# Tokens turned as they land, their root applied behind the products; two queues reordered

## The chip, the cores and the metric

The kernel runs on the 8 cores of one Trainium2 chip, each core with a program of its own and no exchange between them. The metric is the device time in microseconds of the slowest core; a kernel is timed in several runs. In the texts TensorE (PE, and PEld for its weight loads), VectorE (DVE), ScalarE (ACT), GpSimd (POOL) and SyncE (SP) are the engines of a core; SyncE only issues transfers here.

## The reference

A decoder block on 512 tokens of 1024 channels, in float32:

```python
h = rmsnorm(x, g_mix)                    # x / sqrt(mean(x*x) + eps) * g_mix
q, k, v, u, gate_a, gate_s = split(h @ w_in)
attn = diff_attention(q, k, v, ...)      # 8 heads, two softmaxes each: p1 - lam * p2, relative-position bias, causal
y = s5_ssm(u, ...)                       # 32 groups x 64 complex states, scanned over the tokens
z = gelu(y) @ w_glu;  ssm = z_val * sigmoid(z_gate)
x = x + (sigmoid(gate_a) * attn + sigmoid(gate_s) * ssm) @ w_out
x = x + square(relu(rmsnorm(x, g_mlp) @ w1)) @ w2
return rmsnorm(x, g_final)
```

The root of rmsnorm is one number per token. A product of the unscaled, gained tokens with a weight gives rows (or columns) that can be multiplied by that number afterwards.

## The kernel before

Each core computes 64 of the 512 output rows. Its tokens are shifted so that its own 64 are the last of 512 (zeros ahead of them, masked keys), so that all cores run one program. All keys and the state inputs are computed for all 512 tokens, queries and gates for the own 64.

**Weights as units.** All weights are cut into 124 units of 128 rows by 1024 numbers (512 KB). SyncE issues their transfers in the order of use. Units 0 to 35 go through a ring of 8 places (raw); unit u waits until unit u-8 was used (unit_used). Units 36 to 123 ("late") go to places that free up over the kernel: free room, the tables of the state part when these are done, the ring, the token tile itself. Each such place has its wait in load_unit (L343 to L379): two places wait for states_done, others for y_mm, for z_mm (the value-mixing products), for unit_used.

**The front.** Four tiles of 128 tokens land (L332). ScalarE squares each (L482) and takes its root (L486), VectorE inverts it (L763) and scales the tile (L765), TensorE turns it (L1173, eight transposes into eight banks), and ScalarE and VectorE evict the turned banks with the gain g_mix (L505, L769) into hT. Ahead of that TensorE turns the identity 40 times (L1164).

**The blocks.** For 12 units TensorE computes the state inputs u (u_unit: L1188, L1191, four weight units, one at a time) and the queries (own_unit, L1213) in turn, and the bias row (L1232). Then come eight heads. In each: keys of one head for all tokens (L1244), the turn of the previous head's weights (L1269), a part of the state work, two gate units (L1213), and the scores (L1257). VectorE and ScalarE work beside it: key copy to SBUF (copy_k, ScalarE, L540), maximum (pre, L852), exponential (L544), the combine table (post, L861 and L865), and on VectorE the tables of the state part (grow_tables, L889 to L907, and weigh_windows up to L937), the window sums, the scan (L1014), the turning back (turn_states_back, L1020 to L1027). readout (L1331) multiplies the states with C. GpSimd adds the mask to each head's bias (L449) and splits the low halves of the tokens (L461); first_wT_lo (L1049) and late_wT_lo (L1054) make the low halves of the softmax weights.

**Behind the heads.** The GLU units, eight value-mixing products z_tile (L1157 to L1159), the values (L1367), the output projection and the MLP (L1384, L1213).

What sets the order is the order of the code on each engine; every engine waits for semaphores in that order.

## Time and profile before

| | us |
|---|---|
| median of 3 runs | 276.51 (275.36 to 279.3) |
| the profiled execution, its own time | 276.51 |
| its span on the slowest core (core 7) | 274.6 |
| its spans on the other cores | 268.1 to 270.7 |
| TensorE busy, core 7 | 258.5 (94%) |
| VectorE busy, core 7 | 122.0 (44%) |
| ScalarE busy, core 7 | 64.9 (24%) |
| transferred, core 7 | 72.02 MB, mean 262 GB/s |

The page describes core 7. A timeline row gives the start in us from the span's start, the time the row covers, the engine, the source line, the operation, what is written and what is read; rows of equal instructions that follow each other are merged (xN).

### The profile page before, as it was taken

What the parts mean: (1) busy time and instruction counts of PE and PEld (TensorE: products, weight loads), DVE (VectorE), ACT (ScalarE), POOL (GpSimd) and SP (SyncE); (2) the same over time, 40 slices, a digit from 0 to 9 for tenths busy, and PEclk for the clock granted to TensorE, in tenths of its full rate; (3) what the DMA queues carried; (4) which work ended last, traced back from release to release, by engine and by line L of the source; (5) the groups of instructions that cost most, each with busy time, mean ns of one, the idle gap of its engine ahead of it and who ended that gap; (6) DMA issues with size and microseconds to landing.
All of it is one profiled execution on the core that took longest, in us unless ns stands there. A gap on an engine that the chain in (4) does not pass through costs nothing.

```text
span 274.6 us, 4146 instructions; the slowest of 8 cores (268.1 to 274.6 us)
## 1 busy us (share of the span) xinstructions
PE 258.5 (94%) x1610; PEld 144.4 (53%) x1610; DVE 122.0 (44%) x306; ACT 64.9 (24%) x133; POOL 28.2 (10%) x35
## 2 busy tenths in 40 slices
PE   7687899999999999999999999999899999999972
PEld 7542244445668465455464568789456565433210
DVE  0667999980200898898946531111212122200001
ACT  4872000142721112342064331121221110000002
POOL 7000000001001101034607000000000000000000
PEclk9999599999999999999999999999999999999999
DMA  5998999859996347685779999924999999999991
GB/s 117 345 166 181 339 336 338 281 142 300 295 318 242 115 155 202 178 295 195 239 207 326 314 335 329 355 88 128 288 323 330 323 356 347 340 302 328 325 323 44
DMA packets 22347, 72.02 MB, mean 262 GB/s; under 512 B 3096, under 2 KB 3352, under 8 KB 22328
## 3 DMA queue, kind: packets, MB, share of 16 engines
q1 hardware_dynamic: 21696, 70.82, 80.9%
q10 hardware_dynamic: 632, 0.94, 1.5%
q8 instruction: 13, 0.21, 0.3%
q14 instruction: 6, 0.05, 0.1%
HBM read 70.83 MB, written 0.92 MB: 261 GB/s over the span
## 4 chain that ended last, share of the span: by engine, by line
PE 57%; DMA 34%; SPq 6%; issue 1%; ACT 1%; DVE 0%
PE ps L1244 20%; PE ps L1213 10%; DMA raw<-units 7%; PE ps L1188 6%; DMA late_bbd<-units 5%; DMA late_whi<-units 5%; DMA late_zt<-units 5%; DMA late_pk<-units 5%; DMA late_free<-units 5%; DMA late_lam<-units 4%; PE ps L1257 3%; PE ps L1157 3%; PE ps L1159 3%; PE ps L1158 3%; PE ps L1191 3%; PE ps L1269 3%
## 5 line engine op out<-in xcount | busy, mean ns | idle before, releaser
L1244 PE MATMUL ps<-hT,raw 128*128 128x512 f32 x128 | 56.3, 593 | 0.0
L1244 PEld LDWEIGHTS ps<-hT,raw 128*128 128x128 f32 x128 | 24.2, 190 | 30.5 <-issue 30.5
L1213 PE MATMUL ps<-raw,hT 128*64 128x256 f32 x192 | 24.7, 397 | 2.6 <-DMA raw<-units 2.6
L449 POOL TENSOR_TENSOR bias<-bias,mask 128x512 f32<-128x512 f32 x8 | 11.8, 1476 | 122.7 <-DMA bias<-frow_dram 122.7
L1188 PE MATMUL ps<-raw,hT 128*128 128x512 f32 x48 | 21.7, 601 | 0.0
L1213 PEld LDWEIGHTS ps<-raw,hT 128*64 128x64 f32 x192 | 12.8, 140 | 11.6 <-issue 3.2
L852 DVE CUSTOM_DVE_ANT_0 Pm<-ps,bias 128x512 f32<-128x512 f32 x8 | 5.5, 685 | 27.3 <-PE ps L1257 27.3
L511 ACT ACTIVATE tmp<-ps 128x256 f32<-128x256 f32 x12 | 4.5, 386 | 49.4 <-PE ps L1213 45.4
L1188 PEld LDWEIGHTS ps<-raw,hT 128*128 128x128 f32 x48 | 8.8, 190 | 13.6 <-issue 12.8
L1134 DVE SCALAR_TENSOR_TENSOR fr<-ps,x_rs 128x256 f32<-128x256 f32 x8 | 3.4, 425 | 23.8 <-PE ps L1222 23.8
L1145 DVE TENSOR_TENSOR result<-ps,gfin 128x512 f32<-128x512 f32 x1 | 0.7, 692 | 29.8 <-ACT x_sq L702 29.8
L540 ACT ACTIVATE kT<-ps 128x512 f32<-128x512 f32 x8 | 4.8, 598 | 36.5 <-PE ps L1244 36.5
L1157 PE MATMUL ps<-wT_hi,xh_hi 128*128 128x512 f32 x32 | 13.0, 406 | 0.0
L1159 PE MATMUL ps<-wT_hi,xh_lo 128*128 128x512 f32 x32 | 12.5, 390 | 0.0
L1158 PE MATMUL ps<-wT_lo,xh_hi 128*128 128x512 f32 x32 | 12.5, 389 | 0.0
L1097 DVE TENSOR_SCALAR ZT<-ps,cols 128x512 f32<-128x512 f32 x4 | 3.0, 750 | 20.2 <-PE ps L1159 20.2
L544 ACT ACTIVATE Pm<-Pm,mx 128x512 f32<-128x512 f32 x8 | 5.8, 720 | 25.4 <-DVE mx L856 25.4
L461 POOL TENSOR_TENSOR xh_lo<-xh,xh_hi 128x1024 fp32r<-128x1024 f32 x4 | 11.3, 2834 | 0.0
L1164 PE MATMUL ps<-ident 128*128 128x128 f32 x56 | 9.2, 337 | 1.8 <-POOL ident L436 1.8
L1269 PEld LDWEIGHTS ps<-combine,Pm 128*128 128x128 f32 x64 | 8.3, 191 | 3.7 <-issue 3.1
L1164 PEld LDWEIGHTS ps<-ident 128*128 128x128 f32 x56 | 8.6, 180 | 2.6 <-POOL ident L436 1.8
L1191 PE MATMUL ps<-raw,hT 128*64 128x512 f32 x32 | 9.4, 715 | 0.4 <-DMA raw<-units 0.3
(301 smaller groups left out, 405.6 us busy)
## 6 DMA issues: line engine op xcount, KB each, us to landing
raw<-units SPq DMA_DIRECT2D x36, 512.0 KB, 10.2
late_free<-units SPq DMA_DIRECT2D x26, 512.0 KB, 12.5
late_raw<-units SPq DMA_DIRECT2D x16, 512.0 KB, 11.5
late_lam<-units SPq DMA_DIRECT2D x8, 512.0 KB, 10.3
late_xh<-units SPq DMA_DIRECT2D x8, 512.0 KB, 9.5
xh<-x SPq DMA_DIRECT2D x4, 512.0 KB, 8.3
bias<-frow_dram SPq DMA_DIRECT2D x32, 64.0 KB, 3.1
late_e<-units SPq DMA_DIRECT2D x4, 512.0 KB, 9.3
```

Source lines behind the costliest of these rows:

```text
L449: nc.gpsimd.tensor_tensor(bias[:, h % 2, :], bias[:, h % 2, :], mask[:, :], ALU.add).then_inc(bias_masked, 1)
L461: TT(xh_lo[:, :, t, :], xh[:, :, t, :], xh_hi[:, t, :].bitcast(F32).rearrange("p (h c) -> p h c", h=2), ALU.subtract).then_inc(xh_lo_done, 1)
L1157: MM(dst, a_hi, b_hi, start=start, stop=False)
L1158: MM(dst, a_hi, b_lo, start=False, stop=False)
L1159: return MM(dst, a_lo, b_hi, start=False, stop=stop)
L1164: nc.tensor.transpose(ps[:, 1, 0:P], ident[:, :], ident[:, :])
L1188: mm = MM(ps[:, B_SSM + t, :], hT[:, k, WIN * t - OWN:WIN * t + OWN], w_in, start=(k == 0), stop=(k == KT - 1))
L1191: MM(ps[OWN * e:OWN * e + OWN, B_SSM, :], hT[:, k, first:first + OWN], w_in, start=(k == 0), stop=(k == KT - 1), tile_position=(0, OWN * e))
L1213: mm = MM(ps[OWN * e:OWN * e + OWN, group_bank(g), 0:256].rearrange("p (n v) -> p n v", v=P), rows[:, k, :], columns[:, :, e, :], start=(i ...
L1244: mm = MM(ps[:, B_K, :], raw_of(u)[:, c], hT[:, k, :], start=(k == 0), stop=(k == KT - 1))
L1257: MM(ps[:, B_ATT, :], q_diag[:, h, :], kT[:, :], start=True, stop=True).then_inc(score_ready, 1)
L1269: mm = MM(turned_w(h)[:, t, :], Pm[:, P * t:P * t + P], combine[:, :], start=True, stop=True)
```

## The change

- Tokens are turned as they land, unscaled: TensorE waits for the tile's landing alone. Two warm transposes stand between tiles, and 28 instead of 40 ahead of the first.
- ScalarE squares tiles 0 and 1 ahead of the eviction of the turned tokens and tiles 2 and 3 behind it, with one root for all four.
- VectorE inverts the four roots at once and makes four diagonal matrices of them; a product with ones spreads them over a row of 512 on all partitions (norm_rows, behind own unit 2, waits for the bias row's copies), two small products give them shifted by 64 tokens for the state inputs. VectorE copies the results.
- The root is then applied where products are evicted: state inputs, queries and gates on ScalarE by a per-partition scale, keys on VectorE by the row (copy_k moves from ScalarE to VectorE).
- The tiles themselves are scaled by VectorE behind weigh_windows, since the value mixing reads them.
- VectorE's state work is cut into new pieces: add_parts, end_start_state, add_own, the two scans and add_states stand between key copies and softmaxes. readout moves behind head 6's gate units; set_ga ahead of head 7's maximum; first_wT_lo and late_wT_lo of head 6 behind head 7's softmax. GELU moves behind head 6's exponential.
- Queues: the tokens stay first on SyncE's queue, in rows of 4 KB instead of two halves of 2 KB; rates, scale columns and lambdas go on ScalarE's. Behind units 0 and 1 stand only the bias table and its one-hot rows; the state parameters follow unit 3, mask and sub gain unit 11, the own tokens stand behind late unit 27.

The tile xh loses its layout in halves, and a late unit that lands in it is written by a rearranged transfer of the same bytes.

```diff
-WARM_START, WARM_OUT, WARM_H2 = 40, 6, 10
+WARM_START, WARM_X, WARM_OUT, WARM_H2 = 28, 2, 6, 10
...
-            sp.dma_start(xh[:, :, t, :], x[P * t:P * t + P, :].rearrange("p (h c) -> p h c", h=2)).then_inc(x_in[t], 16)
...
+            sp.dma_start(xh[:, t, :], x[P * t:P * t + P, :]).then_inc(x_in[t], 16)
+
+        def load_rows():
+            for src, dst in ((rel_bias, rb[:, :]), (onehot, oneh[:, :])):
+                sp.dma_start(dst, src).then_inc(rel_in, 16)
+
+        def load_bc():
+            sp.dma_start(b_nat[:, :, :, :], ssm_bc[:, 0:2]).then_inc(bc_in, 16)
+            sp.dma_start(c_nat[:, :, :, :], ssm_bc[:, 2:4]).then_inc(bc_in, 16)
+
+        def load_masks():
+            sp.dma_start(mask[:, :], bass.AP(key_mask.tensor, 0, [[0, P], [1, SEQ]])).then_inc(mask_in, 16)
+            sp.dma_start(gsub[:, :], bass.AP(sub_gain.tensor, 0, [[0, P], [1, V_DIM]])).then_inc(gsub_in, 16)
+
+        def load_x_own():
+            for e in range(2):
+                sp.dma_start(x_own[OWN * e:OWN * e + OWN, :], x[SEQ - OWN:, 512 * e:512 * e + 512]).then_inc(x_own_in, 16)
 
...
         for u in range(U_LATE):
             load_unit(u)
             if u == 1:
-                load_params()
+                load_rows()
+            if u == 3:
+                load_bc()
+            if u == 11:
+                load_masks()
...
+            if n == L_QD - 1:
+                sp.wait_ge(k_copied, N_HEADS)
+                load_x_own()
...
+                               (cols_of, cols[:, :], cols_in),
...
-        for t in range(TOK):
+        for t in (0, 1):
             square_x(t)
-            root_x(t)
-
         act.wait_ge(cols_in, 16)
         for k in range(0, KT, 2):
             act.wait_ge(turned, k + 1)
             nc.scalar.activation(hT[:, k, :], ps[:, turn_bank(k), :], COPY, scale=g1_col[:, k:k + 1]).then_inc(hT_act, 1)
-
-        def evac(i, src):
+        for t in (2, 3):
+            square_x(t)
+        root_x()
...
+            nc.scalar.activation(u_own[:, :], ps[0:OWN, B_SSM, :], COPY, scale=rstd_u[0:OWN, 0:1]).then_inc(u_copied, 1)
...
+                nc.scalar.activation(u_sb[:, w, :], ps[:, B_SSM + w, :], COPY, scale=rstd_u[:, w:w + 1]).then_inc(u_copied, 1)
...
+            if u == K_UNIT[7]:
+                gelu_y()
+                nc.scalar.activation(own_ms[:, 3:4], eps_t[:, :], ACT.Exp).then_inc(table_loaded, 1)
...
-        for t in range(TOK):
-            dve.wait_ge(x_rt, t + 1)
-            nc.vector.reciprocal(rstd[:, t:t + 1], ms[:, 1, t:t + 1]).then_inc(x_rstd, 1)
-            dve.wait_ge(x_rstd, t + 1)
-            TS(xh[:, :, t, :], xh[:, :, t, :], rstd[:, t:t + 1], None, ALU.mult).then_inc(x_scaled, 1)
...
+        dve.wait_ge(x_rt, 1)
+        nc.vector.reciprocal(rstd[:, 1:TOK + 1], ms[:, 1, :]).then_inc(x_rstd, 1)
+        dve.wait_ge(x_rstd, 1)
+        nc.vector.tensor_copy(rstd[:, 0:1], rstd[:, TOK:TOK + 1]).then_inc(x_diag, 1)
+        for t in range(TOK):
+            TS(diag[:, t, :], ident[:, :], rstd[:, t + 1:t + 2], None, ALU.mult).then_inc(x_diag, 1)
...
+        dve.wait_ge(rows_mm, 2)
+        TS(rstd_row[:, :], ps[:, 2, :], 1.0, None, ALU.mult).then_inc(rows_set, 1)
+        TS(rstd_u[:, :], ps[:, 3, 256:256 + TOK], 1.0, None, ALU.mult).then_inc(rows_set, 1)
+        dve.wait_ge(rows_set, 2)
+        for rows, src in ((slice(0, OWN), rstd_u[0:OWN, 0:1]), (slice(OWN, P), rstd[OWN:P, TOK:TOK + 1])):
+            TS(rstd_o[rows, 0:1], src, 1.0, None, ALU.mult).then_inc(rows_set, 1)
+        dve.wait_ge(rows_set, 4)
+        TS(rstd_o[:, 1:2], rstd_o[:, 0:1], 0.5, None, ALU.mult).then_inc(rows_set, 1)
...
+        def copy_k(h):
+
+            dve.wait_ge(unit_used, K_UNIT[h] + 1)
+            if h:
+                dve.wait_ge(score_ready, h)
+            TT(kT[:, :], ps[:, B_K, :], rstd_row[:, :], ALU.mult).then_inc(k_copied, 1)
...
+        dve.wait_ge(turned, KT)
+        for t in range(TOK):
+            TS(xh[:, t, :], xh[:, t, :], rstd[:, t + 1:t + 2], None, ALU.mult).then_inc(x_scaled, 1)
+        copy_k(0)
...
         for h in range(1, N_HEADS - 1):
+            copy_k(h)
+            if h == 2:
+                add_parts()
+            elif h == 3:
+                end_start_state()
+            elif h == 4:
+                add_own()
+            elif h == 5:
+                scan_own(1)
+            elif h == 6:
+                add_states()
             pre(h)
             post(h)
             if h == 1:
                 read_drive()
+            elif h == 2:
                 sum_windows()
-            elif h == 2:
                 start_state()
+            elif h == 3:
                 read_own()
-            elif h == 3:
-                scan_own()
             elif h == 4:
+                scan_own(0)
+            elif h == 5:
                 turn_states_back()
-            elif h == 5:
+            elif h == 6:
                 add_skip()
-                set_ga()
-            elif h == 6:
-                first_wT_lo()
-                late_wT_lo(FIRST)
-
+
+        copy_k(N_HEADS - 1)
+        set_ga()
         pre(N_HEADS - 1)
         post(N_HEADS - 1)
+        first_wT_lo()
+        late_wT_lo(FIRST)
         late_wT_lo(N_HEADS - 1)
         dve.wait_ge(drained_act, G_GS + 2)
...
-            pe.wait_ge(x_scaled, t + 1)
+            if t:
+                keep_warm(WARM_X, t)
+            pe.wait_ge(x_in[t], 16)
             for k in range(KT):
-                mm = nc.tensor.transpose(ps[:, turn_bank(k), P * t:P * t + P], xh[:, k // 4, t, P * (k % 4):P * (k % 4) + P], ident[:, :])
+                mm = nc.tensor.transpose(ps[:, turn_bank(k), P * t:P * t + P], xh[:, t, P * k:P * k + P], ident[:, :])
                 if t == TOK - 1:
...
+        def norm_rows():
+
+            pe.wait_ge(frow_out, 2)
+            pe.wait_ge(x_diag, TOK + 1)
+            MM(ps[:, 2, :], ones[:, :], diag[:, :, :].rearrange("p t c -> p (t c)"), start=True, stop=True).then_inc(rows_mm, 1)
+            for e in range(2):
+                mm = MM(ps[OWN * e:OWN * e + OWN, 3, 256:256 + TOK], ident[:, OWN * (1 - e):OWN * (1 - e) + OWN], rstd[:, e:e + TOK],
+                        start=True, stop=True, tile_position=(0, OWN * e))
+            mm.then_inc(rows_mm, 1)
...
+            if u == 2:
+                norm_rows()
...
-            elif h == 6:
-                readout()
...
+            elif h == 6:
+                readout()
```

How the order moves at three places, read from the programs (engine order only, no time). First VectorE around the first key copy, before: the window weights (win_w) end and the maximum of head 0 follows.

```order
L936 TENSOR_TENSOR win_w<-pwt 128x16 [waits prep]
L937 TENSOR_TENSOR win_w<-pwt 128x16
L852 ISA Pm,mx<-ps,bias 128x512 [waits bias_masked,score_ready,prep]
L852 ISA mx 128x1
L856 TENSOR_SCALAR mx<-mx 128x1 [waits score_read]
L861 RECIPROCAL sums<-sums 128x1 [waits exp_done]
```

After, the same place: the four tiles are scaled and head 0's keys (kT) are copied in between.

```order
L971 TENSOR_TENSOR win_w<-pwt 128x16
L977 TENSOR_SCALAR xh<-xh,rstd 128x1024 [waits turned,prep]
L977 TENSOR_SCALAR xh<-xh,rstd 128x1024 x3
L879 TENSOR_TENSOR kT<-ps,rstd_row 128x512 [waits unit_used]
L887 ISA Pm,mx<-ps,bias 128x512 [waits bias_masked,score_ready]
L887 ISA mx 128x1
```

The scores of head 0, for which TensorE needs that copy, now stand behind five more operations of VectorE than they had ahead of them. Second, VectorE from head 5's softmax to head 6's, before (rt holds the states):

```order
L865 TENSOR_SCALAR combine<-lam_ident,sums 128x64 [waits rinv_ready]
L1020 TENSOR_TENSOR rt<-rt,E_96 128x1024 [waits scanned]
L1021 TENSOR_TENSOR rt<-rt,E_96 128x1024
L1023 TENSOR_TENSOR rt<-rt,E_96 128x1024 [waits prep]
L1024 TENSOR_TENSOR rt<-rt,E_96 128x1024
L1025 TENSOR_TENSOR rt<-rt 128x1024
L1027 TENSOR_TENSOR rt<-rt 128x1024 [waits prep]
L852 ISA Pm,mx<-ps,bias 128x512 [waits wT_ready,bias_masked,score_ready]
```

After: the key copy of head 6 stands ahead of the two sums that the readout waits for.

```order
L900 TENSOR_SCALAR combine<-lam_ident,sums 128x64 [waits rinv_ready]
L1067 TENSOR_TENSOR rt<-rt,E_98 128x1024 [waits scanned]
L1068 TENSOR_TENSOR rt<-rt,E_98 128x1024
L1070 TENSOR_TENSOR rt<-rt,E_98 128x1024 [waits prep]
L1071 TENSOR_TENSOR rt<-rt,E_98 128x1024
L879 TENSOR_TENSOR kT<-ps,rstd_row 128x512 [waits score_ready,unit_used]
L1076 TENSOR_TENSOR rt<-rt 128x1024 [waits prep]
L1078 TENSOR_TENSOR rt<-rt 128x1024 [waits prep]
L887 ISA Pm,mx<-ps,bias 128x512 [waits wT_ready,bias_masked,score_ready]
```

The sums moved behind a wait for TensorE's keys of head 6 (unit_used). Third, TensorE in front of the second block of state inputs, after; before, the row of L1308 and the one above it were not there:

```order
L1280 MATMUL ps<-raw,hT 64x256 [waits early_in2]
L1280 MATMUL ps<-raw,hT 64x256 x3
L1306 MATMUL ps<-diag,ones 128x512 [waits x_diag,frow_out]
L1308 MATMUL ps<-rstd,ident 64x4 x2
L1258 MATMUL ps<-raw,hT 64x512 [waits hT_dve,hT_act,early_in3]
L1258 MATMUL ps<-raw,hT 64x512
```

The new product waits for x_diag (VectorE's diagonals) and frow_out (its copies of the bias row), and the block of state inputs stands behind it.

## Rows read from the trace of the kernel before

**Rows 1.** Spans of the cores and their mean granted clock.

```profile
core 0: 270.4 us, clock 0.991
...
core 7: 274.6 us, clock 0.985
```

**Rows 2.** Core 7, chain of waits that ended last: start, us, what.

```profile
12.61 17.95 DMA raw<-units
...
186.72 0.24 PE ps L1159
```

**Rows 3.** Core 0, timeline of TensorE, last value-mixing product: start, us, engine, line.

```profile
182.49 0.39 PE L1159 MATMUL ps<-wT_hi,xh_lo 128*128 128x512 f32 x1
```

**Rows 4.** Core 7, a window: busy PE, PEld, DVE, ACT, POOL, clock, DMA, GB/s.

```profile
180.00:190.00 10.00, 10.00 (x89) 8.56 (x89) 1.50 (x2) 0.69 (x1) 0.00 (x0) 1.00 0.06 17
```

**Rows 5.** Core 7, waits of TensorE: us in total, times, longest.

```profile
PE ps L1213 <- DMA raw<-units: 2.6, 1, 2.6
```

**Rows 6.** The page, core 7: granted clock in tenths, 40 slices of 6.9 us.

```profile
PEclk9999599999999999999999999999999999999999
```

**Rows 7.** Core 0, landing of the four token tiles, then of unit 0.

```profile
DMA to landing us min/median/max: 7.7/9.8/11.5
...
DMA to landing us min/median/max: 10.5/10.5/10.5
```

**Rows 8.** Core 0, timeline of the start.

```profile
14.27 1.06 ACT L482 ACTIVATE junk<-xh 128x1024 f32<-128x1024 f32 x1 [0.21 <-DMA xh<-x]
...
15.98 0.75 DVE L765 TENSOR_SCALAR xh<-xh,rstd 128x1024 f32<-128x1024 f32 x1
17.22 2.42 ACT L505 ACTIVATE hT<-ps,cols 128x512 f32<-128x512 f32 x4 [1.47 <-PE ps L1173]
...
18.05 1.94 PE L1191 MATMUL ps<-raw,hT 128*64 128x512 f32 x8 [0.17 <-ACT hT L505]
...
22.91 0.18 DVE L777 TENSOR_TENSOR prm<-prm 128x16 f32<-128x16 f32 x1 [2.18 <-ACT prm L611]
```

**Rows 9.** Core 0, timeline of the bias row's copies up to the first scores.

```profile
26.54 0.68 DVE L814 TENSOR_SCALAR frow<-ps 8x512 f32<-8x512 f32 x1 [0.49 <-PE ps L1233]
27.15 0.27 DVE L815 TENSOR_SCALAR frow<-ps 8x128 f32<-8x128 f32 x1
...
28.21 1.89 PE L1191 MATMUL ps<-raw,hT 128*64 128x512 f32 x8
...
63.67 0.17 DVE L937 TENSOR_TENSOR win_w<-pwt 128x16 f32<-128x16 f32 x1
...
67.58 1.02 PE L1257 MATMUL ps<-kT,q_diag 128*128 128x512 f32 x2
```

**Rows 10.** Core 0, timeline of head 6: VectorE, GpSimd, TensorE.

```profile
121.38 1.22 DVE L1020 TENSOR_TENSOR rt<-rt,E 128x1024 f32<-128x1024 f32 x1
...
124.91 2.29 DVE L1024 TENSOR_TENSOR rt<-rt,E 128x1024 f32<-128x1024 f32 x1
...
126.08 6.62 POOL L461 TENSOR_TENSOR xh_lo<-xh,xh_hi 128x1024 fp32r<-128x1024 f32 x2
128.09 1.13 PE L1257 MATMUL ps<-kT,q_diag 128*128 128x512 f32 x2
...
130.42 3.37 DVE L1027 TENSOR_TENSOR rt<-rt 128x1024 f32<-128x1024 f32 x1
...
137.00 1.17 PE L1331 MATMUL ps<-rt,cbd 128*32 128x64 f32 x64
138.11 1.95 PE L1213 MATMUL ps<-raw,hT 128*64 128x256 f32 x16
```

**Rows 11.** Core 0, timeline of head 7: VectorE and TensorE.

```profile
144.48 3.95 DVE L1049 TENSOR_TENSOR wT_lo<-wT,wT_hi 128x1536 fp32r<-128x1536 f32 x1
...
152.89 0.26 DVE L865 TENSOR_SCALAR combine<-lam_ident,sums 128x64 f32<-128x64 f32 x1
...
153.55 1.11 PE L1269 MATMUL ps<-combine,Pm 128*128 128x64 f32 x8
```

More of the change, by code:

```diff
@@ L153, in build @@
     hT = sb("hT", [P, KT, SEQ])
-    xh = sb("xh", [P, 2, TOK, D_MODEL // 2])
+    xh = sb("xh", [P, TOK, D_MODEL])
     bias = sb("bias", [P, 2, SEQ])
@@ L178, in late_places @@
         t = sb(f"late_{name}", [P, places, 1024], offset=offset)
-        return [t[:, i, :] for i in range(places)]
-    free_p, bbd_p, bbT_p, bb_p, decay_p, e1_p, lam_p, cbd_p, raw_p, qd_p, pk_p, xh_p, xhi_p, whi_p, zt_p = (
+        return [t[:, i, :].rearrange("p (h c) -> p h c", h=2) for i in range(places)]
+    free_p, bbd_p, bbT_p, bb_p, decay_p, e1_p, lam_p, cbd_p, raw_p, qd_p, pk_p, xhi_p, whi_p, zt_p = (
         late_places(name, places, at[first] + skip) for name, first, skip, places in
@@ L202, in build @@
     c_nat = sb("c_nat", [P, 2, PAIRS, SSM_GROUP], offset=at["u_own"])
+    x_own = sb("x_own", [P, 512], offset=at["rstd_row"])
+    junk2 = sb("junk2", [P, 1024], offset=at["wT"] + 4096)
+    diag = sb("diag", [P, TOK, P], offset=at["kT"])
     em = sb("em", [P, 2, 1024], offset=at["lam_T"] + 8192)
@@ L286, in raw_of @@
     def raw_of(u):
-        return raw[:, u % RING, :] if u < U_LATE else late[LATE_ORDER[u - U_LATE]]
+        return raw[:, u % RING, :].rearrange("p (h c) -> p h c", h=2) if u < U_LATE else late[LATE_ORDER[u - U_LATE]]
     def hT_ready(eng, k):
@@ L378, in load_unit @@
                 sp.wait_ge(unit_used, U_OUT)
-            sp.dma_start(late[place], units[u]).then_inc(late_in[n % LATE_FLIGHTS], 16)
+            dst, src = late[place], units[u]
+            if place in range(L_XH, L_XHI):
+                src = src.rearrange("p (h c) -> p h c", h=2)
+            else:
+                dst = dst.rearrange("p h c -> p (h c)")
+            sp.dma_start(dst, src).then_inc(late_in[n % LATE_FLIGHTS], 16)
         def load_bias(h):
@@ L733, in _ @@
         link(TT(row(TH), row(A_IM), row(DT), ALU.mult))
-        dve.wait_ge(lam_in, 16)
-        for j in range(2):
-            link(TT(lamv[:, j, 0, :], lamv[:, j, 0, :], lamv[:, j, 1, :], ALU.mult))
         settle()
-        for j in range(2):
-            nc.vector.tensor_reduce(nlam[:, j:j + 1], lamv[:, j, 0, :], mybir.AxisListType.X, ALU.add).then_inc(lam_dots, 1)
         BIG = 1.5 * 2.0 ** 23
@@ L758, in _ @@
         STT(out=row(ABS), in0=row(RED), scalar=-1.0, in1=row(RED), op0=ALU.mult, op1=ALU.max).then_inc(args_ready, 1)
-        for t in range(TOK):
-            dve.wait_ge(x_rt, t + 1)
-            nc.vector.reciprocal(rstd[:, t:t + 1], ms[:, 1, t:t + 1]).then_inc(x_rstd, 1)
-            dve.wait_ge(x_rstd, t + 1)
-            TS(xh[:, :, t, :], xh[:, :, t, :], rstd[:, t:t + 1], None, ALU.mult).then_inc(x_scaled, 1)
+        dve.wait_ge(lam_in, 16)
+        for j in range(2):
+            link(TT(lamv[:, j, 0, :], lamv[:, j, 0, :], lamv[:, j, 1, :], ALU.mult))
+        settle()
+        for j in range(2):
+            nc.vector.tensor_reduce(nlam[:, j:j + 1], lamv[:, j, 0, :], mybir.AxisListType.X, ALU.add).then_inc(lam_dots, 1)
         dve.wait_ge(cols_in, 16)
@@ L1038, in set_ga @@
         def set_ga():
+            dve.wait_ge(gsub_in, 16)
+            TS(gsub[:, :], gsub[:, :], (1.0 - LAM_INIT) * 0.5, None, ALU.mult).then_inc(gsub_ready, 1)
             dve.wait_ge(gsub_ready, 1)
@@ L1240, in keys @@
             else:
-                pe.wait_ge(frow_out, 2)
+                pe.wait_ge(rows_set, 2)
             for k in range(KT):
-                c = slice(P * k, P * k + P)
-                mm = MM(ps[:, B_K, :], raw_of(u)[:, c], hT[:, k, :], start=(k == 0), stop=(k == KT - 1))
+                c = slice(P * (k % 4), P * (k % 4) + P)
+                mm = MM(ps[:, B_K, :], raw_of(u)[:, k // 4, c], hT[:, k, :], start=(k == 0), stop=(k == KT - 1))
             mm.then_inc(unit_used, 1)
```

87 lines of the change are left out of this document (38 added, 49 removed).

## The prediction, made blind

> **What bounds the kernel now.** I read the spans of the cores first, then who waits on TensorE, the chain of waits, and the engines' timelines from front to back.
>
> The spans [rows 1] say which core is timed: core 7 took 274.6 us, core 0 took 270.4. The profiled execution is the one timed at 276.51 us, the median of the three runs, so 1.9 us lie around the span. The chain of core 7 [rows 2] has three stretches. A weight unit that SyncE issued at 12.61 landed 17.95 us later, at 30.6; from there one matmul follows the other until the last value-mixing product ends at 186.96; the rest is weights. On core 0 that last product begins at 182.49 [rows 3] and ends near 182.7. From there to the end it is 87.6 us on core 7 and 87.7 us on core 0, so this tail is one length. It is paid by transfers: the places of the next units come free only with that last product, and the transfer engines were busy for a share of 0.06 in the ten us around it [rows 4]. So **a microsecond gained or lost before that product is one at the end**, as long as the earlier units have landed by then.
>
> Before it TensorE is the bound and nearly never waits. On core 7 it waited 2.6 us for a unit [rows 5]; behind that the page's clock line [rows 6] has one slice of 6.9 us at half speed (the 1.2 GHz level). That stall and the halved clock are why core 7 is 4 us behind core 0. On core 0 the chain starts differently: the last token tile starts its squares at 14.27, is scaled until 16.73, ScalarE begins the eviction of the turned tiles at 17.22, products start at 18.05 [rows 8].
>
> **The change, part by part, on core 0** (the pattern of six other cores, which have no stall).
>
> *Start of the products.* A tile need no longer be squared, rooted and scaled before it is turned. From the last tile's landing at 14.25 (the square at 14.27 had waited for it) to the eviction it now takes the 0.5 us that lay between the scaling's end and the eviction [rows 8]. Evictions thus run from 14.75 to 17.2 instead of 17.22 to 19.64. But the first unit landed 10.5 us after its issue at 5.6, at 16.2 [rows 7], so products begin there, not at 15.6: **1.85 us earlier** than 18.05.
>
> *ScalarE behind it.* Two squares (1.06 us and a 0.19 us read each, 2.5) and one root (0.3) now stand behind the evictions: they end at 20.0. The stretch with two table loads from the evictions' end to VectorE's first product with the sines (19.64 to 22.91, 3.27 us [rows 8]) follows unchanged: 23.2, **0.3 us later** than before. VectorE's diagonal (four scalings of 128 columns and a reciprocal, about 1 us) fits into the idle time ahead of it.
>
> *A new wait.* The rows of roots need a product (norm_rows) that stands in front of the second weight block and waits for the copies of the bias row. These [rows 9] began at 26.54 after 0.49 us idle for TensorE; now TensorE is early, so they end at 27.42+0.3-0.49=27.2. TensorE arrives at 16.2+(28.21-18.05)=26.4 and **waits 0.9 us**; the new products cost about 0.65 (one of 512 columns, 0.47 by the four pairs of half height in the 1.89 us at 28.21, and two tiny ones). The second block starts at 27.95 for 28.21: of the 1.85 us, 0.25 are left.
>
> *VectorE's chain.* It gets, behind the bias row, the wait for these products (0.75 us) and five copies of roots (1.35: one of 512 columns like the 0.68 us row [rows 9], the others 0.16 with their gaps); gsub (0.15) leaves. It starts the state tables at 29.2 instead of 27.45 and ends the window weights at 63.84+1.75=65.6. Then four tiles are scaled (0.75 each, 0.67 in a row: 2.7) and the first key copy, now its own, costs 0.7: 69.0. In the old kernel ScalarE did it, and the first scores started at 67.58 [rows 9]. TensorE arrives at 67.35 and **waits 1.7 us**: the first scores stand at 69.05, **1.45 us later than before**. Whatever the start gains is swallowed here, since both engines hang on the same landing.
>
> *Heads 1 to 5.* The key copies (0.65 each) and the state work stand between scores, split in new places. Counted forward with the old durations, each copy ends before TensorE reaches the scores; nearest is head 3, whose copy I put at 107.6 for 108.3 (estimates). No term, offset stays +1.45.
>
> *Head 6.* The readout has moved behind the two gate units, so TensorE arrives at 137.0+1.88+1.45=140.3 (it stood at 137.00, and the gate units after it take 1.88 [rows 10]). VectorE: scores of head 5 end near 128.09+1.17+1.45=130.7, softmax 2.1, four turning products (1.22 each, 4.67 together when undisturbed, from the row at 121.38) to 137.5, key copy 0.65, two sums 2.4: 140.55. That alone is 0.25 us of wait. But in the old trace this work was stretched: GpSimd's two splits ran from 126.08 for 6.62 us, and VectorE's rows beneath read 2.29 and twice 3.37 instead of 1.22, 5.4 us more [rows 10]. Now the splits begin near 127.3 and meet a scan and a softmax first; I put 1.5 us of stretch on the products, between 0 and 5.4. **Wait 1.75 us** (0.25 to 5.6).
>
> By the Trainium skill (SBUF, section on the two separate sides) a VectorE operation with two SBUF inputs and a GpSimd operation that reads SBUF exclude each other for a whole instruction. Two splits at about 2.3 us undisturbed would by it hold VectorE 4.6 us at most, in place of 5.4.
>
> *Head 7.* The low halves of six heads' weights (first_wT_lo) and of head 6 moved behind head 7's softmax, and TensorE's turn of head 7 waits for them. Before, it began 0.4 us after the softmax's last row (152.89+0.26 to 153.55 [rows 11]). Now 1536 columns come between: 3.95 us in the old row, beneath GpSimd; by 1.15 us per 1024 columns 1.7 when alone, and 0.42 for head 6. GpSimd's last splits should have ended (about 155.1 for 156.3), so 1.7. **Wait 1.7 us** (to 4.0).
>
> *Queues.* Scale columns on ScalarE's queue take one issue off SyncE's, behind the tokens either way. Own tokens, mask, sub gain and state parameters leave the front: by their shapes 1.2 MB ahead of unit 2 on every core. On core 7 these are what stood between the landings of units 1 and 2, so its stall goes and it becomes an ordinary core. The mask now stands ahead of unit 12, and the bias of head 7 behind two units that wait for the states; by counting issues forward I put 3 and 4 us of slack on them (estimates). Token tiles now travel in rows of 4 KB, not two of 2 KB; they landed 7.7 to 11.5 us after their issue [rows 7]. No row prices this: 0 if the chip's memory sets it, 3 us if the slow first microseconds do. Between the ends, the last tile landed 1.9 us before unit 0, both as fast as the queue gets, so only the first microseconds can improve, and I take **1.0 us earlier**, and it shifts everything, since all the chain hangs on the landing.
>
> **Sum.** Core 0: 270.4+1.45+1.75+1.7=275.3; less 1.0 gives 274.3, with 1.9 around it **276.2 us**, against 276.51 measured. The stall of core 7 (4 us) pays for three new waits of TensorE.
>
> **Rivals.** *Early tiles, no handover missed (0.33).* Tiles land up to 3 us earlier and the stretch stays at 0: 276.2-2.0-1.5=272.7. If VectorE instead always finishes before TensorE arrives, 270.4-1.85-1.0+1.9 gives 269.5. For it: the key copies leave a ScalarE queue and states are spread evenly. Against: 1.7 us at the first scores is plain addition. *Half clock (0.15), the slower side.* If the stretch stays at 5.4 us, TensorE idles 5.6 us ahead of the readout. On core 7 the idle 2.6 us were followed by 6.9 us at half speed, 3.4 us lost. 276.2+3.9+3.4=283.5. It decides where a single wait comes near to 2.6 us; the three of the forecast stay under 1.8. *The stall only moves (0.08).* The mask still travels slowly and unit 12 is late past its 3 us: 279 to 281. The forecast itself, 274 to 279, has 0.44.
>
> **Numbers.** 2%, about what a measurement of this kernel can tell from no change, is 5.5 us: below 271.0 is faster, above 282.0 slower. Half of the first rival lies below 271.0, with little from elsewhere: 0.18. Of half clock most and a bit of the stall lie above: 0.13. The rest is 0.69. The range 269.5 to 282.0 leaves out about 0.07 and 0.13.
>
> **What would show it.** In the profile of the changed kernel: products starting within 0.5 us of unit 0's landing; idle TensorE of about 0.9 us ahead of norm_rows, 1.7 ahead of the first scores and released by VectorE's key copy, 1 to 2 ahead of the readout, 1.7 ahead of the last turn, released by wT_lo; no wait for a unit near 26; a tail of 87.6 us. First scores later than 70 or earlier than 67 would break the chain from the landing; a tail over 90 us would mean that units had not landed in time.

## The result, and the profile after

The changed kernel takes **283.3 us** (median of 4 runs, 282.9 to 285.0) against 276.0 (4 runs, 275.4 to 279.3): a ratio of **1.030, 95% interval 1.025 to 1.035** (the two medians alone give 1.027). It is slower, and 1.3 us above the upper end of the predicted range.

In the experiments the kernel before was timed beside each kernel; ratios are to those runs. Some executions had the cores of a die at a lower clock throughout and are left out, which leaves one execution of e3, two of e9, and of e8 only cores 0 to 3 of the profiled one.

Spans of the cores and their granted clock (profiled execution, timed at 283.3):

```profile
core 0: 278.5 us, clock 0.989
core 1: 276.6 us, clock 0.982
core 2: 274.0 us, clock 0.996
core 3: 279.3 us, clock 0.979
core 4: 281.5 us, clock 0.977
core 5: 276.8 us, clock 0.981
core 6: 277.4 us, clock 0.981
core 7: 279.5 us, clock 0.983
```

No core stands out as core 7 did in [rows 1] (3.9 us behind the next; here 2.0). The loss is on all of them: the mean over the cores is 278.0, before it was 270.3. So the question is not what one core met, but what all have in common. The waits of TensorE on core 0 (us in total, times, longest) name it:

```profile
PE ps L1346 <- DVE wT_lo L1107: 3.3, 1, 3.3
PE ps L1334 <- DVE kT L879: 1.8, 1, 1.8
PE ps L1306 <- DVE frow L838: 0.8, 1, 0.8
PE ps L1408 <- DVE rt L1078: 0.3, 1, 0.3
```

Four waits on VectorE that the kernel before did not have. The page of core 4 (granted clock in tenths, 40 slices of 7.0 us) shows a second thing; its low slices 23 and 24 lie behind the first of these waits:

```profile
PEclk9989999999999999999999869999999999999998
```

The windows of core 4 over this place (TensorE, its weight loads, VectorE, ScalarE, GpSimd busy; clock; transfer share; GB/s):

```profile
158.00:160.00 2.00, 0.52 (x3) 0.55 (x4) 1.33 (x2) 0.00 (x0) 0.00 (x0) 0.90 0.98 295
160.00:162.00 2.00, 2.00 (x11) 1.66 (x12) 0.23 (x1) 0.64 (x2) 0.00 (x0) 0.50 1.01 264
162.00:164.00 2.00, 2.00 (x12) 1.08 (x10) 0.96 (x3) 0.01 (x1) 0.00 (x0) 0.50 0.99 360
164.00:166.00 2.00, 2.00 (x13) 1.05 (x10) 0.42 (x1) 0.00 (x0) 0.00 (x0) 0.50 1.05 326
```

TensorE is idle for most of two microseconds, then fully busy at 0.50, the 1.2 GHz level, for six.

I cut the spans of all cores at the start of five matmuls that both kernels have: the first of the first scores, the last of head 7's scores, the last of the last turn (head 7's weights), the first of the value mixing, the last of the values. Lengths in us, each the mean over the eight cores of one profiled execution (e1 to e7 are the experiments below):

| stage | before | after | e1 | e2 | e6 | e3 | e4 | e7 |
|---|---|---|---|---|---|---|---|---|
| start to the first scores | 67.3 | 68.6 | 68.4 | 68.6 | 68.7 | 66.8 | 68.5 | 66.5 |
| to head 7's scores | 82.6 | 83.1 | 83.1 | 83.1 | 83.1 | 83.1 | 83.1 | 83.2 |
| to the last turn of weights | 4.1 | 7.6 | 5.8 | 5.8 | 7.8 | 7.6 | 4.1 | 4.2 |
| to the first value mixing | 5.5 | 7.5 | 6.4 | 6.4 | 5.5 | 6.9 | 5.5 | 5.5 |
| to the last values | 31.2 | 31.2 | 31.2 | 31.2 | 31.2 | 31.2 | 31.2 | 31.2 |
| rest | 79.5 | 80.0 | 79.1 | 79.6 | 79.9 | 80.0 | 79.4 | 79.4 |
| span, mean of the cores | 270.3 | 278.0 | 274.0 | 274.7 | 276.3 | 275.6 | 271.9 | 270.0 |

Of the 7.7 us, 3.5 are in front of the last turn, 2.0 right behind it, 1.3 ahead of the first scores (1.9 beside the seven cores before that had no stall), 0.5 between the first scores and head 7's, most of it at head 6, and 0.5 in the rest, whose cause is open. The long wait at head 7, on core 0 (VectorE, GpSimd, TensorE; start, us):

```profile
149.29 4.68 POOL L486 TENSOR_TENSOR xh_lo<-xh,xh_hi 128x1024 fp32r<-128x1024 f32 x2
...
149.87 0.69 DVE L879 TENSOR_TENSOR kT<-ps,rstd_row 128x512 f32<-128x512 f32 x1 [3.88 <-PE ps L1321]
150.48 1.24 DVE L1092 TENSOR_SCALAR gsub<-gsub 128x128 f32<-128x128 f32 x1
151.76 2.75 DVE L1096 SCALAR_TENSOR_TENSOR ga<-ga,gsub 128x512 f32<-128x512 f32 x1
154.44 0.68 DVE L887 CUSTOM_DVE_ANT_0 Pm<-ps,bias 128x512 f32<-128x512 f32 x1
...
156.56 1.75 DVE L1102 TENSOR_TENSOR wT_lo<-wT,wT_hi 128x1536 fp32r<-128x1536 f32 x1
...
158.79 1.21 PE L1346 MATMUL ps<-combine,Pm 128*128 128x64 f32 x8 [3.31 <-DVE wT_lo L1107]
```

Answering to [rows 11]: the subtraction alone costs 1.75 as predicted (3.95 had been its length beside GpSimd). But the gate's scaling, two rows that take 0.22 and 0.69 us where GpSimd is quiet (experiment e2), takes 4.0 from start to end beside GpSimd's last two splits. It stands *ahead* of head 7's softmax, whose scores had begun at 151.62 and are read only at 154.44. In the kernel before, the same scaling and the same splits did not meet (core 0):

```profile
134.72 1.84 SPq L389 DMA_DIRECT2D bias<-frow_dram  x4
...
139.00 0.68 DVE L1043 SCALAR_TENSOR_TENSOR ga<-ga,gsub 128x512 f32<-128x512 f32 x1
...
142.15 4.66 POOL L461 TENSOR_TENSOR xh_lo<-xh,xh_hi 128x1024 fp32r<-128x1024 f32 x2
```

And GpSimd is late because SyncE is: the bias of head 7, which GpSimd must mask first, was issued at 134.72 before, and now at 141.62, behind two units whose places wait for the last of VectorE's new state pieces:

```profile
131.63 1.72 SPq L397 DMA_DIRECT2D late_raw<-units  x2
140.76 0.80 SPq L397 DMA_DIRECT2D late_e<-units  x2
141.62 2.60 SPq L407 DMA_DIRECT2D bias<-frow_dram  x4
```

So the cut of the state work into pieces moved its end back (from 133.8 to 140.7), that moved a transfer, that moved GpSimd, and GpSimd met VectorE's moved gate scaling. The last link is tested below; the ones ahead of it are read from the trace alone.

### The profile page after: what moved, and what is told of

Read it like the earlier page. It is cut to its first block, busy times and chain, and to the rows that moved or that the text cites. A ratio compares the mean times of both kernels' runs of the same rounds, so it can differ in the third digit from the quotient of the medians.

```text
span 281.5 us, 4158 instructions; the slowest of 8 cores (274.0 to 281.5 us)
## 1 busy us (share of the span) xinstructions
PE 261.0 (93%) x1610; PEld 146.2 (52%) x1610; DVE 120.6 (43%) x321; ACT 60.2 (21%) x122; POOL 27.6 (10%) x35
## 4 chain that ended last, share of the span: by engine, by line
PE 38%; DMA 32%; DVE 19%; ACT 4%; issue 3%; SPq 2%; ACTq 0%; DVEq 0%
PE ps L1321 15%; PE ps L1280 6%; DMA late_bbd<-units 5%; DMA late_free<-units 5%; DMA late_pk<-units 5%; DMA xh<-x 5%; DMA late_zt<-units 5%; DMA late_whi<-units 4%; DMA late_lam<-units 4%; PE ps L1334 3%; PE ps L1222 3%; PE ps L1224 3%; PE ps L1223 3%; PE ps L1346 2%; SPq L397 2%
## 5 line engine op out<-in xcount | busy, mean ns | idle before, releaser
L1280 PE MATMUL ps<-raw,hT 128*64 128x256 f32 x192 | 23.6, 386 | 0.0
L474 POOL TENSOR_TENSOR bias<-bias,mask 128x512 f32<-128x512 f32 x8 | 10.7, 1334 | 129.1 <-DMA bias<-frow_dram 129.1
L1346 PEld LDWEIGHTS ps<-combine,Pm 128*128 128x128 f32 x64 | 9.0, 206 | 6.3 <-issue 6.3
L1346 PE MATMUL ps<-combine,Pm 128*128 128x64 f32 x64 | 8.8, 286 | 2.5 <-DVE wT_lo L1107 2.5
L1334 PE MATMUL ps<-kT,q_diag 128*128 128x512 f32 x16 | 9.0, 644 | 1.7 <-DVE kT L879 1.7
L879 DVE TENSOR_TENSOR kT<-ps,rstd_row 128x512 f32<-128x512 f32 x8 | 5.5, 690 | 11.1 <-PE ps L1321 11.0
L537 ACT ACTIVATE tmp<-ps 128x256 f32<-128x256 f32 x10 | 3.7, 383 | 29.9 <-PE ps L1280 25.8
## 6 DMA issues: line engine op xcount, KB each, us to landing
late_lam<-units SPq DMA_DIRECT2D x8, 512.0 KB, 11.6
```

The costliest lines, as they stand in the source:

```text
L474: nc.gpsimd.tensor_tensor(bias[:, h % 2, :], bias[:, h % 2, :], mask[:, :], ALU.add).then_inc(bias_masked, 1)
L1280: mm = MM(ps[OWN * e:OWN * e + OWN, group_bank(g), 0:256].rearrange("p (n v) -> p n v", v=P), rows[:, k, :], columns[:, :, e, :], start=(i ...
L1334: MM(ps[:, B_ATT, :], q_diag[:, h, :], kT[:, :], start=True, stop=True).then_inc(score_ready, 1)
L1346: mm = MM(turned_w(h)[:, t, :], Pm[:, P * t:P * t + P], combine[:, :], start=True, stop=True)
```

## The experiments

My theory after the traces: (1) the wait ahead of the last turn is the largest part, and it is two causes of equal size, the subtractions and the stretched gate scaling; (2) the clock falls because of this wait; (3) ahead of the first scores the early start is taken back by VectorE's longer chain. Rivals stand in the expectations.

**e1_lo_early.** The changed kernel with the subtractions early again.

```diff
             elif h == 6:
                 add_skip()
+                first_wT_lo()
 
         copy_k(N_HEADS - 1)
+        late_wT_lo(FIRST)
         set_ga()
         pre(N_HEADS - 1)
         post(N_HEADS - 1)
-        first_wT_lo()
-        late_wT_lo(FIRST)
```

> The low halves of the weights go back ahead of head 7: those of six heads behind the skip of head 6, where VectorE stood idle for 3.9 us, that of head 6 behind the last key copy. Theory A (the wait ahead of the last turn, 3.3 us on core 0, has two causes of equal size: 2.2 us of subtractions moved behind the softmax, and the gate's scaling ahead of it, 4.0 us for 0.8 because GpSimd's last splits run beside it): the wait shrinks to 1.5 to 2.0, not to 0; idle TensorE of under 2 us no longer brings the clock down, so the stretch from the turn to the value mixing is 5.5 us again for 7.5 on the mean; time 283.3-1.6-2.0=279.7. Theory B (the subtractions alone cause the wait): wait 0 to 0.4, 278.0 or less. Theory C (the clock falls for another reason than this wait): the wait shrinks and the clock still falls, 281.7.

Measured: 279.2 us, ratio 1.015 (1.006 to 1.023). The wait is 2.0 on core 0 and 1.6 on the mean, released by the softmax now and not by a subtraction; the gate scaling still reads 1.01 and 2.75 us on core 0:

```profile
PE ps L1346 <- DVE combine L900: 2.0, 1, 2.0
```

Theory A on time and wait. One point of it failed: idle TensorE of under 2 us did bring the clock down. It fell on the four cores with the longer waits (1.8 to 2.7 us on cores 0, 2, 4, 6, stretch to the value mixing 7.1 or 7.2), and stayed up on the others (1.1 to 1.3, stretch 5.5 or 5.6).

**e2_ga_late.** The converse: only the gate scaling moves.

```diff
         copy_k(N_HEADS - 1)
-        set_ga()
         pre(N_HEADS - 1)
         post(N_HEADS - 1)
         first_wT_lo()
         late_wT_lo(FIRST)
         late_wT_lo(N_HEADS - 1)
+        set_ga()
```

> Only the scaling of the attention gate (two instructions) moves from ahead of head 7's scores to behind the last low half; the subtractions stay where the change put them. Theory A (two causes of equal size): head 7's scores are read at 152.8 instead of 154.4 on core 0, the wait ahead of the last turn is 1.6 to 2.0 us instead of 3.3, the clock stays up; 279.7. Theory B (subtractions alone): wait still 3.3, 283.3. Rival D (GpSimd's splits now stretch the subtractions instead): wait 2.5 to 3.3 and the clock still falls, 282.5 to 283.3.

Measured: 279.6 us, ratio 1.014 (1.006 to 1.023). The scores of head 7 are read at once and the wait is 1.7 us on all eight cores, released by the subtraction:

```profile
152.24 0.69 DVE L887 CUSTOM_DVE_ANT_0 Pm<-ps,bias 128x512 f32<-128x512 f32 x1 [2.21 <-PE ps L1334]
...
154.38 1.75 DVE L1102 TENSOR_TENSOR wT_lo<-wT,wT_hi 128x1536 fp32r<-128x1536 f32 x1
...
158.48 0.22 DVE L1092 TENSOR_SCALAR gsub<-gsub 128x128 f32<-128x128 f32 x1
158.73 0.69 DVE L1096 SCALAR_TENSOR_TENSOR ga<-ga,gsub 128x512 f32<-128x512 f32 x1
```

Theory A again; B (subtractions alone) falls with e1 and e2 together, since either edit takes 1.8 us off the stage and neither takes it all. The clock fell on cores 0, 2, 5 and 7 (0.50 on core 0 from 158 to 160 us, stretch 7.2), with the same wait of 1.7 on those where it did not (1.00 on core 1, stretch 5.5 or 5.6).

**e8_splits_early.** GpSimd's splits 2 and 3 ahead of head 7's bias.

```diff
             if h == 6:
-                split_xh((0, 1))
-        split_xh((2, 3))
+                split_xh((0, 1, 2, 3))
```

> GpSimd's last two splits go ahead of head 7's bias, to follow the first two at 132 instead of 149 us; nothing else differs from the changed kernel. Theory A (what stretches VectorE is GpSimd's split beside it, wherever it lies): gate scaling takes 0.8 instead of 4.0 us, the wait ahead of the last turn falls to 1.7, and the four products that turn the states back, now beside a split, last longer, so TensorE waits 2 to 4 us ahead of the readout instead of 0.3; 281.5 to 284. Rival (the gate's scaling is long of itself): the wait ahead of the last turn stays at 3.3.

Measured on cores 0 to 3: spans of 278.5 to 281.2, the gate scaling 0.22 and 0.69 us, the wait ahead of the last turn 1.7. The cost has moved ahead of the readout:

```profile
125.39 11.26 POOL L486 TENSOR_TENSOR xh_lo<-xh,xh_hi 128x1024 fp32r<-128x1024 f32 x4
...
134.32 3.42 DVE L1066 TENSOR_TENSOR rt<-rt,E 128x1024 f32<-128x1024 f32 x1
137.66 1.21 DVE L1067 TENSOR_TENSOR rt<-rt,E 128x1024 f32<-128x1024 f32 x1
...
144.19 1.96 PE L1407 MATMUL ps<-rt,cbd 128*32 128x64 f32 x64 [4.09 <-DVE rt L1077]
```

The product beside the split takes 3.42 us, the next one, with GpSimd done, 1.21. TensorE waits 4.1 us and the readout behind it takes 1.96 instead of 1.17 us, at a fallen clock (0.50). Behind the later wait of 1.7 us the clock stayed up on all four cores (stretch 5.5). Theory A: it is GpSimd's split beside VectorE that costs, wherever it lies. By the Trainium skill (SBUF — State Buffer, section on the two separate sides) a VectorE operation with two SBUF inputs and a GpSimd operation that reads SBUF exclude each other on a shared pair of ports for a whole instruction. The extra 2.2 us of this row is about one split (two of them took 4.68 in the changed kernel), so the trace agrees. The 128-column gsub row, which has one tensor input, was held up too (1.24 for 0.22 in the changed kernel).

**e6_warm.** Thirty idle transposes fill the wait ahead of the last turn.

```diff
             if u == U_GLU + 1:
+                pe.wait_ge(k_copied, N_HEADS)
+                for _ in range(30):
+                    nc.tensor.transpose(ps[:, B_K, 0:P], ident[:, :], ident[:, :])
                 turn_w(N_HEADS - 1)
```

> Thirty idle transposes (3.6 us at full clock) into a free bank ahead of the last turn of the changed kernel; they fall into its wait of 2.5 to 3.8 us. Theory A (after this wait TensorE's clock falls on seven of eight cores, 2.0 us on the mean): the turn comes at the same time or up to 0.5 later, and the stretch from it to the value mixing is 5.5 us on every core instead of 7.5; 281.5. Rival (the stretch is longer for another reason, late units or a drain): it stays 7.5 and the time is 283.5.

Measured: 280.3 us, ratio 1.016 (1.007 to 1.025), 1.2 below the expectation. TensorE on core 0:

```profile
155.01 3.50 PE L1515 MATMUL ps<-ident 128*128 128x128 f32 x30
158.34 1.00 PE L1346 MATMUL ps<-combine,Pm 128*128 128x64 f32 x8
159.28 5.40 PE L1280 MATMUL ps<-late_free,yg 128*64 128x256 f32 x48
```

The stage to the last turn is as long as in the changed kernel (7.8 for 7.6), and the next is 5.5 us on every core instead of 7.5. Theory A: the 2.0 us there are the clock, and the clock falls because of the idle time ahead, not for late units or a drain.

**e3_x_on_act.** The four token scalings move from VectorE, ahead of the first key copy, to ScalarE, behind its transfer of the bias row.

```diff
-        dve.wait_ge(turned, KT)
-        for t in range(TOK):
-            TS(xh[:, t, :], xh[:, t, :], rstd[:, t + 1:t + 2], None, ALU.mult).then_inc(x_scaled, 1)
...
+                act.wait_ge(turned, KT)
+                act.wait_ge(x_rstd, 1)
+                for t in range(TOK):
+                    nc.scalar.activation(xh[:, t, :], xh[:, t, :], COPY, scale=rstd[:, t + 1:t + 2]).then_inc(x_scaled, 1)
```

> The four scalings of the tokens (2.7 us on VectorE ahead of the first key copy) run on ScalarE, which is idle from 37 to 44 us. Theory A: the first scores no longer wait (1.8 us on core 0), all behind them comes 1.7 us earlier and the wait ahead of the last turn stays at 3.3 with its clock fall: 281.6. Rival (the stream of weights and the bias of head 7 do not come earlier with the scores, so the wait ahead of the last turn grows by what was gained): 283.3.

Measured: 281.0 us in one execution. The first scores no longer wait and stand 53.0 us behind the first eviction of turned tokens on all eight cores, in the changed kernel 54.8 to 55.0; the wait ahead of the last turn stays (2.3 to 3.9). The clock fell behind it on seven cores; on core 0 it stayed up after 2.3 us. Theory A, without an interval.

**e4_all.** e1, e2 and e3 together, and the roots' product one unit later, with its copies on VectorE behind the state parameters.

```diff
-            if u == 2:
+            if u == 3:
                 norm_rows()
```

> Low halves early, gate scaled last, tokens scaled on ScalarE, and the product of the roots one unit later with its copies behind the state parameters. Theory A: no wait ahead of the roots' product (0.8), of the first scores (1.8) and of the last turn (3.3), no clock fall (2.0): 283.3-0.8-1.8-3.3-2.0=275.4, with 0.5 of stretch by GpSimd either way. If the start of the products (2.2 us earlier than before on the mean) then really counts, it is 274 to 275, just faster than the kernel before (276.0). Rival (the stream of weights sets the end once TensorE is early): the products behind the value mixing wait for units, tail over 81 us instead of 79.5, and the time is 276 to 278.

Measured: 276.1 us, ratio 1.004 (1.000 to 1.008), 0.7 above theory A. The rest is 79.4, so the rival's late units are not it. Waits and fallen clock at head 7 are gone (4.1 and 5.5 in the table): the two moves e1 and e2 tested one at a time account for all of it. The first scores did not gain what e3 had shown. One unit later is 7.3 us later, since unit 3 is a block of state inputs, and VectorE reached the copies first:

```profile
34.66 0.69 DVE L869 TENSOR_SCALAR rstd_row<-ps 128x512 f32<-128x512 f32 x1 [4.45 <-PE ps L1308]
```

My edit had put a wait of 4.45 us into the engine that sets the first scores.

**e7_rows_back.** As e4, with the product in its old place.

```diff
-            if u == 3:
+            if u == 2:
                 norm_rows()
```

> The version with all moves, but the product of the roots back in its old place ahead of the second weight block; its copies stay behind the state parameters. Theory A (with the product one unit later, VectorE stood behind it until 37 us and ate what the scaling on ScalarE had given; now it doesn't wait): the first scores stand 52.5 to 53.0 us behind the first eviction of turned tokens, against 54.9 in the changed kernel and 55.7 with all moves; 273.5 to 274.5, below the kernel before (275.1). Rival (the slowest core's late token tile sets the time whatever follows): 275.5 to 276.5.

Measured: 274.8 us, ratio 0.997 (0.994 to 1.001): no slower than before. First scores 53.0 us behind the first eviction, theory A; the time is 0.3 above its interval. The mean over cores is 270.5 in seven executions (269.9 in 16 of the kernel before): all of the loss is recovered, and nothing is gained. From the products' start to the first scores TensorE now takes 51.5 us on core 0 (13.92 to 65.39), for 49.5 before (18.05 to 67.58): the wait for the bias row (0.5) and the roots' products (1.2) cost what the early start had given. (Of the 4.1 us by which this core starts earlier, 2.4 are its last token tile, which landed at 11.9 for 14.3.)

**e5_old_new_queues.** The kernel before with the change's queues alone (diff as in the change; gsub is scaled in set_ga, and the tokens keep their two pieces).

> The kernel before with the queues of the change alone: scale columns on ScalarE's queue, rows, state parameters, mask, sub gain and own tokens where the change loads them (gsub is scaled in front of the gate for that); tokens still in two pieces of 2 KB per row, normalization and engines as before. Theory A (queues take away the stall of one core, 4 us in the trace of before, and move no landing of tokens): no core waits for a unit near 28, the slowest is at 271 to 272, time 273.5. Rival B (the change's queues spread the landings of the last token tile from 12.1 to 14.3 over the cores to 12 to 15.5, which the slowest core pays): no stall, but a slowest core at 273 to 274, time 275.5. Rival C (the stall is elsewhere or not in every run): 275.0 as the kernel before.

Measured: 275.4 us, ratio 1.001 (0.997 to 1.005), mean over the cores 270.5. Rival B or C by the time, not A. The profiled execution shows two effects that cancel. No core waits for a weight unit at the front, and the first scores stand 50.3 or 50.4 us behind the first eviction on all eight cores, where core 7 before needed 56.4: the stall is gone. But the first evictions come at 17.8 on the mean, for 16.2 before. VectorE works on the lambdas ahead of scaling the first token tile, and these landed later (core 0, before and in this run):

```profile
8.68 0.36 DVE L736 TENSOR_TENSOR lamv<-lamv 128x64 f32<-128x64 f32 x2 [5.12 <-DMA lamv<-lambdas]
...
11.47 0.36 DVE L751 TENSOR_TENSOR lamv<-lamv 128x64 f32<-128x64 f32 x2 [7.35 <-DMA lamv<-lambdas]
```

The last token tile landed at 13.4 on the mean for 13.1, so rival B has the smaller part of it. In the changed kernel the transposes do not wait for VectorE, and there this loss is not paid; so what the queues are worth there is not shown by this run, only that they make no difference in the kernel before.

**e9_old_lo_late.** The kernel before with its two subtractions behind head 7's softmax.

```diff
             elif h == 6:
-                first_wT_lo()
-                late_wT_lo(FIRST)
 
         pre(N_HEADS - 1)
         post(N_HEADS - 1)
+        first_wT_lo()
+        late_wT_lo(FIRST)
         late_wT_lo(N_HEADS - 1)
```

> The converse on the kernel before: only its two low-half subtractions (six heads' and head 6's) move behind head 7's softmax; gate scaling, splits and queues stay where they were, so GpSimd is done 5 us earlier. Theory A: a wait of 1.7 us ahead of the last turn on every core, as with the gate scaled late in the changed kernel (1.7 on all eight), and a fallen clock behind it on about half of the cores (there the stretch to the value mixing was 7.2 on four and 5.5 on four), 1.7+0.85=2.5 us on the mean over the cores, some 2.5 to 3.3 on the slowest: 277.9 to 278.7 against 275.3. Rival (a wait of 1.7 us does not bring the clock down here, as the one of 1.8 ahead of the first scores did not): 277.1.

Measured: 280.8 us on the mean of two executions, ratio 1.009 (1.003 to 1.015); the kernel before stood at 278.6 in these runs. The mean over the cores rose by 2.5 us (271.8 to 274.3), the predicted sum. The wait is 1.7 us on all eight cores, and behind it the same 48 matmuls take 7.09 us on core 0 and 5.40 on core 3:

```profile
155.89 7.09 PE L1212 MATMUL ps<-late_free,yg 128*64 128x256 f32 x48
...
155.43 5.40 PE L1212 MATMUL ps<-late_free,yg 128*64 128x256 f32 x48
```

Theory A. Five cores fell, three did not. So this one move, which looks free in the order of instructions, costs about 2.5 us by itself.

**e10_frow_act.** e7, and what it had left over: ScalarE copies the bias row, its constant tail is a memset, the two sums of the states stand ahead of head 6's key copy.

```diff
-        dve.wait_ge(frow_mm, 1)
-        TS(frow[:, 0:512], ps[0:N_HEADS, 2, :], 1.0, None, ALU.mult).then_inc(frow_out, 1)
-        TS(frow[:, 512:BIAS_W], ps[0:N_HEADS, 3, 0:BIAS_W - 512], 0.0, MASKED, ALU.mult, ALU.add).then_inc(frow_out, 1)
...
+        nc.gpsimd.memset(frow[:, 512:BIAS_W], MASKED).then_inc(frow_out, 1)
...
+                act.wait_ge(frow_mm, 1)
+                nc.scalar.activation(frow[:, 0:512], ps[0:N_HEADS, 2, :], COPY).then_inc(frow_out, 1)
                 set_decay()
```

> The version with all moves and the roots' product in its old place, and three more: ScalarE copies the bias row (VectorE has its sine chain in front of that copy), its constant tail is set by GpSimd at the start instead of by a matmul and a copy, and at head 6 the two sums of the states stand ahead of the key copy. Theory A (what is left of the early start is eaten by the wait for the bias row, 0.2 to 1.1 us by core, and by the roots' product, 1.2 us, which stays): the first scores stand 51.8 to 52.3 us behind the first eviction for 53.0, no wait ahead of the readout (0.34 before), so 1.2 us less than the 274.8 of its predecessor: 273.6, against 275.3 of the kernel before. Rival (VectorE's tables become what the first scores wait for): 52.8 to 53.0 and 274.5. Rival (the slowest core's last token tile sets the time): no difference that can be told, 274.8.

Measured: 276.3 us against 278.6 in the same runs, ratio **0.991 (0.988 to 0.995)**. No wait is left ahead of the roots' product, the first scores or the readout, and the first scores stand 51.7 to 52.8 us behind the first eviction, 52.2 on the mean. This version is faster than the kernel before by 0.9%, a gain of 2.3 us where theory A had 1.7; the 273.6 it named was missed with the level of these runs. Only 0.5 us of the gain are in the mean over the cores (271.3 for 271.8); the rest is the distance of the slowest core from it, 2.9 for 4.8. e7 was not timed beside it, and the three moves of e10 were not tried apart.

## Why the prediction was wrong, step by step

- **Products start earlier.** Right: 15.41 on core 0 for 16.2, with 14.15 for the first eviction (17.22 in [rows 8]). They still hang on unit 0 as forecast: their weight load waits 0.8 us for it. It was issued at 3.09 instead of 5.63, which the sum had not counted.

```profile
14.15 2.42 ACT L528 ACTIVATE hT<-ps,cols 128x512 f32<-128x512 f32 x4 [2.99 <-PE ps L1240]
...
15.41 1.94 PE L1258 MATMUL ps<-raw,hT 128*64 128x512 f32 x8 [0.60 <-ACT hT L528]
...
26.55 1.12 PE L1306 MATMUL ps<-diag,ones 128*128 128x512 f32 x2 [0.80 <-DVE frow L838]
27.60 0.28 PE L1308 MATMUL ps<-rstd,ident 128*64 128x4 f32 x4
27.74 1.92 PE L1258 MATMUL ps<-raw,hT 128*64 128x512 f32 x8
```

- **Wait and cost ahead of the second block.** The wait was 0.8 for 0.9. The products cost 1.2 us (26.55 to 27.74), not 0.65: a float32 product of 512 columns is 0.53 us *twice* in the row, as the bias row's always was (two entries, 1.02); I had priced it from a row of half height. It fell on an engine that waited later anyway.
- **First scores.** Their place was right, the chain ahead of it with errors that cancel: 69.08 for 69.05 on core 0, wait 1.8 for 1.7, released by the key copy.
- **Landing 1.0 us earlier.** Missed. The last token tile landed at 13.2 on the mean over the cores, as before (13.1), and on core 0 0.6 earlier (13.7 for 14.3). Whole rows and a shorter front of the queue moved nothing that these two executions show.
- **Heads 1 to 5.** Right: the offset stays at 1.6 from head 1 to head 5.
- **Head 6, 1.75 us.** Too large: 0.3. GpSimd's splits ended at 132.3, 0.7 us ahead of the four products, which took 1.22 each. Here the mechanism was named and did not bite; e8 shows that it would have (4.1).

```profile
125.67 6.63 POOL L486 TENSOR_TENSOR xh_lo<-xh,xh_hi 128x1024 fp32r<-128x1024 f32 x2
...
133.00 1.22 DVE L1067 TENSOR_TENSOR rt<-rt,E 128x1024 f32<-128x1024 f32 x1
...
140.74 1.17 PE L1408 MATMUL ps<-rt,cbd 128*32 128x64 f32 x64 [0.34 <-DVE rt L1078]
```

- **Head 7, "wait 1.7 us (to 4.0)".** This step failed in size: 3.3, and 2.5 to 3.8 over the cores. The subtractions were right (1.7, by e2 and e9). What was left out is the gate scaling ahead of the softmax, stretched by GpSimd. I had looked for GpSimd beside the subtractions only, and had it gone by 155.1; it ended at 154.0, but the damage was done upstream.
- **The clock.** The half-clock rival had the right mechanism at the wrong place and at too high a price: I gave it 0.15, at the readout, with a wait of 5.6 us and 3.4 us lost, where 0.3 and nothing came; that its 283.5 is next to the measured 283.3 is luck. And I wrote that it decides "where a single wait comes near to 2.6 us; the three of the forecast stay under 1.8". Both halves are wrong. The wait was 3.3, and 1.7 us were enough on four and on five of eight cores (e2, e9). Mean cost 2.0 us, at the last turn.
- **The stall of core 7.** "The stall of core 7 (4 us) pays for three new waits of TensorE" is the second large error: the sum took core 0's span (270.4) for that of the slowest core to be. The spans of 16 executions of the kernel before have a mean of 269.9 and a slowest core at 273.5 on average, whichever core it is; four of the changed kernel 278.6 and 281.8, ten of e5 270.5 and 273.5. The slowest core is 3 us above the mean with or without that stall. Core 4 of the changed kernel is slowest where the last tile landed latest (15.1).
- **Tail 87.6.** On core 0 from the end of the mixing, near 189.6, to 278.5 it is 88.9; on the mean the rest grew by 0.5.

In sum: predicted 274.3 for core 0, measured 278.0 on the mean of the cores in the profiled execution. Of these 3.7, 1.8 are the wait at head 7, 2.0 the clock, 1.0 the landing, 0.5 the rest and 0.4 the first scores (1.9 later than on the seven cores without the stall, for 1.45); head 6 gives 1.3 back, and 0.7 is core 0's span above the mean of those seven (269.7). The four executions together have a mean of 278.6, 0.6 more; the slowest core adds 3.2, which the sum did not have, and with 1.9 around it that makes 283.7, for 283.3 measured.

The first scores and the waits of 0.8 and 1.8 were as forecast, so the model of the front was good enough; it was the interplay of three engines at head 7 that was not followed to its end.

## What to carry to other kernels

Work that is moved to just ahead of a softmax or another step that TensorE waits for must be priced with GpSimd's work beside it (here 4.0 us for 0.9), and the new time of that work must be followed back through the queue that feeds it. Where TensorE is the bound, a wait of 1.7 us can cost 3.4: move an operation into a hole of its engine that is already there (VectorE stood idle 3.9 us ahead of head 7's key copy), and not behind the last thing that releases TensorE. Make the sum for the mean core and add the distance of the slowest one as measured over many executions, instead of calling one slow core of one trace a fault that will be mended.
